# A residual block on 8 cores: the first weight transfers regrouped, four transposes moved, six transfers of 8 blocks

## The edit

Pieces and transfers are cut another way. The two h blocks that come between the v blocks (one piece, one transfer) become two pieces and two transfers. The later six h blocks (three pieces of two) arrived as a transfer of four blocks and one of six, the six with c's first four blocks; now each piece up to b's last is a transfer of its own. The transfers of 8 blocks, four of them (blocks 64 to 95), become six (64 to 111). Of x's eight transposes on TensorE, which all stood behind v's first half, two go ahead of the first h piece, two into the middle of the second h piece, and four stay. The order of the DMA issues is adapted.

```diff
...
 
 def pieces():
 
-    out = [Piece("v", 0, 0, 0, 1), Piece("v", 0, 0, 1, 1), Piece("h", 0, 0, 0, 2), Piece("v", 0, 0, 2, 1), Piece("v", 0, 0, 3, 1)]
+    out = [Piece("v", 0, 0, 0, 1), Piece("v", 0, 0, 1, 1), Piece("h", 0, 0, 0, 1), Piece("h", 0, 0, 1, 1), Piece("v", 0, 0, 2, 1), Piece("v", 0, 0, 3, 1)]
     out += [Piece("v", 0, 0, k0, 2) for k0 in range(JB, KB, 2)]
     out += [Piece("h", 0, 0, k0, 2) for k0 in range(2, KB, 2)]
     for kind in IN_ORDER[2:]:
...
 
 
 TRANSFER_BLOCKS = 4
-LONG_TRANSFERS = range(64, 96)
+LONG_TRANSFERS = range(64, 112)
 SHORT_TRANSFERS = 20
 
 
 def transfers():
 
-    out = [range(n, n + 1) for n in range(V_END + 1)]
-    out += [range(V_END + 1, V_END + 3), range(V_END + 3, H_END + 2)]
-    first = H_END + 2
+    out = [range(n, n + 1) for n in range(B_END + 1)]
+    first = B_END + 1
     while first < len(PIECES):
         size = 2 * TRANSFER_BLOCKS if START[first] in LONG_TRANSFERS else TRANSFER_BLOCKS
         if BLOCKS - START[first] <= SHORT_TRANSFERS:
...
             sp.dma_start(front_and_raw[:, REST:FRONT + WIDE], head_in).then_inc(raw_landed[0], 16)
             load(1)
             load(2)
+            load(3)
 
             def load_x_t_rest(i):
                 at = slice((REST_PARTS[i].start - PAIR) * T, (REST_PARTS[i].stop - PAIR) * T)
                 sp.dma_start(front_and_raw[:, at], x_t_rest_in[:, at]).then_inc(x_t_rest_landed[i], 16)
 
             load_x_t_rest(0)
-            load(3)
             load(4)
+            load(V_HALF)
             load_x_t_rest(1)
-            for t in range(V_HALF + 1, TRANSFER_OF[H_END + 1] + 1):
+            for t in range(TRANSFER_OF[V_HALF] + 1, TRANSFER_OF[H_END + 1] + 1):
                 load(t)
             sp.dma_start(pool_map_head[:, :], map_in).then_inc(pool_map_landed, 16)
             for t in range(TRANSFER_OF[H_END + 1] + 1, len(TRANSFERS)):
...
             act.wait_ge(consts_ready, 2)
             nc.scalar.activation(halo_t[:, :, 0:HALO], halo_scaled_t[:, :, :], ACT.Copy).then_inc(halo_hi_ready, 1)
             split_hi(2)
+            split_hi(3)
             activations_hi(0, REST_PARTS[0])
-            split_hi(3)
             split_hi(4)
+            split_hi(V_HALF)
             activations_hi(0, REST_PARTS[1])
-            split_hi(5)
+            split_hi(V_HALF + 1)
             split_hi(V_END)
 
             for n in range(V_END + 1, len(PIECES)):
...
             activations_lo(0, range(PAIR))
             split_lo(1)
             split_lo(2)
+            split_lo(3)
             activations_lo(0, REST_PARTS[0])
-            split_lo(3)
             split_lo(4)
+            split_lo(V_HALF)
             activations_lo(0, REST_PARTS[1])
-            split_lo(5)
+            split_lo(V_HALF + 1)
             split_lo(V_END)
 
             for n in range(V_END + 1, len(PIECES)):
...
                 pe.wait_ge(hid_ready, c + 1)
                 transpose_blocks(BANK_HID[c % 2], hid[:, c % 2, :], hid_transposed)
 
+            def transpose_x(blocks):
+                for k in blocks:
+                    done = nc.tensor.transpose(psum[BANK_ROWS[k // JB]][:, k % JB * P:(k % JB + 1) * P], x_t(k), ident[:, :])
+                    if k % JB == JB - 1:
+                        done.then_inc(rows_transposed, 1)
+
+            def transpose_x_rest(i):
+                pe.wait_ge(x_t_rest_landed[i], 16)
+                transpose_x(REST_PARTS[i])
+
+            pe.wait_ge(ident_ready, 1)
+            transpose_x(range(PAIR))
             for n in range(2, len(PIECES)):
                 p = PIECES[n]
                 if n == V_HALF + 1:
-
-                    pe.wait_ge(ident_ready, 1)
-                    for landed in x_t_rest_landed:
-                        pe.wait_ge(landed, 16)
-                    for k in range(KB):
-                        done = nc.tensor.transpose(psum[BANK_ROWS[k // JB]][:, k % JB * P:(k % JB + 1) * P], x_t(k),
-                                                   ident[:, :])
-                        if k % JB == JB - 1:
-                            done.then_inc(rows_transposed, 1)
+                    transpose_x_rest(1)
                 if p.kind == "ff1" and p.k0 == 0 and p.c >= 2:
                     pe.wait_ge(hid_ready, p.c - 1)
                 if n == V_END + 1:
...
                     pe.wait_ge(halo_summed, 1)
                     nc.tensor.matmul(psum[BANK_HALO_SQUARES][0:2 * HALO, 0:1], halo_sums[:, :, :].rearrange("p i t -> p (i t)"),
                                      ones[:, 0:1], start=True, stop=True).then_inc(halo_squares_added, 1)
-                if n == B_END + 1:
+                if n == 3:
+                    products(n, lambda: transpose_x_rest(0), 2)
+                    halo_products(n).then_inc(piece_done, 1)
+                elif n == B_END + 1:
                     products(n, transpose_b, 8).then_inc(piece_done, 1)
                 elif n == OUT_END[1]:
                     products(n, lambda: transpose_stream(0), 6).then_inc(piece_done, 1)
```

## The computation

```python
xn = rmsnorm(x, norm_mix_g)
h, b, c, v = split(xn @ w_in)                    # 512 columns each
y_conv = b * causal_conv3(c * h, conv_w)
y_pool = grouped_linear(trailing_means(v, windows=(2, 4, 8, 16)) - v, pool_w) * pool_scale
x = x + concat(y_conv, y_pool) @ w_out
xn = rmsnorm(x, norm_mlp_g)
x = x + square(relu(xn @ w_ff1)) @ w_ff2
return rmsnorm(x, norm_final_g)
```

## The kernel as it stood

| | |
|---|---|
| time, median of 3 runs (lowest, highest) | 160.31 us (160.1, 160.63) |
| the profiled execution's own time | 160.48 us |
| its span on the slowest core (all cores) | 158.6 us (157.4 to 158.6) |
| TensorE busy in matmuls | 148.9 us, 94% |
| VectorE, ScalarE busy | 127.8 us (81%), 116.7 us (74%) |
| DMA | 47.77 MB, mean 301 GB/s |
| TensorE in the stretch 16 to 25 us | busy 8.19 of 9.00 us |
| TensorE in the stretch 25 to 45 us | busy 20.00 of 20.00 us |
| the DMA engines' share in the stretch 16 to 25 us, and in 112 to 135 us | 1.00, 1.00 |

### Profiler output for the unedited kernel

The page is one execution under the profiler, slowest core; times in us unless marked ns, Lnnn a source line. Parts: engine busy times, 40 slices in busy tenths (PEclk is TensorE's granted clock), DMA queues, the critical chain, the costliest instruction groups (busy, mean ns, idle before and its releaser), DMA issues.

```text
span 158.6 us, 2607 instructions; the slowest of 8 cores (157.4 to 158.6 us)
## 1 busy us (share of the span) xinstructions
PE 148.9 (94%) x710; PEld 122.1 (77%) x710; DVE 127.8 (81%) x154; ACT 116.7 (74%) x151; POOL 11.8 (7%) x26
## 2 busy tenths in 40 slices
PE   6989989999999999999999999999999999999930
PEld 6758856888878888788888888888888888889820
DVE  0657476978888989999996996999896689999852
ACT  3377258699798929598789959797786899797331
POOL 4384006000000000000000000000000000000020
PEclk9999999999999999999999999999999999999997
DMA  5899999999999999999999999999999999992003
GB/s 145 222 301 333 328 319 352 345 347 329 353 333 341 351 355 331 351 351 331 335 312 353 333 331 314 327 353 314 351 335 331 353 354 329 333 343 101 0 0 132
DMA packets 8077, 47.77 MB, mean 301 GB/s; under 512 B 896, under 2 KB 1280, under 8 KB 3968
## 3 DMA queue, kind: packets, MB, share of 16 engines
q1 hardware_dynamic: 7920, 47.35, 89.0%
q10 hardware_dynamic: 144, 0.26, 0.4%
HBM read 47.09 MB, written 0.52 MB: 300 GB/s over the span
## 4 chain that ended last, share of the span: by engine, by line
PE 80%; DMA 9%; DVE 3%; SPq 3%; ACT 2%; issue 1%; DVEq 0%; ACTq 0%
PE bank L804 67%; DMA raw<-weights 9%; PE bank L819 3%; PE bank L861 3%; SPq L344 2%; PE bank L852 2%; PE bank L855 2%; ACT w_hi L427 1%; DVE x_rows L615 1%; DVE w_lo L544 1%; SPq L352 1%; PE bank L888 1%; PE bank L897 1%; PE bank L886 1%; PE bank L917 1%
## 5 line engine op out<-in xcount | busy, mean ns | idle before, releaser
L544 DVE TENSOR_TENSOR w_lo<-raw,w_hi 128x1024 fp32r<-128x1024 f32 (+2 forms) x79 | 103.1, 1344 | 17.2 <-ACT w_hi L427 16.4
L427 ACT ACTIVATE w_hi<-raw 128x1024 fp32r<-128x1024 f32 (+2 forms) x79 | 87.3, 1149 | 15.2 <-DMA raw<-weights 12.8
L804 PE MATMUL bank<-w_hi,xt_hi 128*128 128x512 f32 x104 | 32.9, 406 | 0.9 <-ACT w_hi L427 0.9
L804 PE MATMUL bank<-w_lo,xt_hi 128*128 128x512 f32 x104 | 31.9, 396 | 0.7 <-DVE w_lo L544 0.6
L804 PE MATMUL bank<-w_hi,xt_lo 128*128 128x512 f32 x104 | 31.3, 391 | 0.0
L804 PEld LDWEIGHTS bank<-w_lo,xt_hi 128*128 128x128 f32 x104 | 19.1, 188 | 6.8 <-issue 3.0
L804 PEld LDWEIGHTS bank<-w_hi,xt_lo 128*128 128x128 f32 x104 | 19.5, 188 | 4.3
L804 PEld LDWEIGHTS bank<-w_hi,xt_hi 128*128 128x128 f32 x104 | 18.6, 190 | 5.0 <-issue 1.9
L804 PE MATMUL bank<-w_lo,left_hi 128*128 128x512 f32 x64 | 19.4, 391 | 0.0
L804 PE MATMUL bank<-w_hi,left_hi 128*128 128x512 f32 x64 | 19.3, 392 | 0.0
L804 PE MATMUL bank<-w_hi,left_lo 128*128 128x512 f32 x64 | 19.2, 392 | 0.0
(11 more groups left out here) (105 smaller groups left out, 106.0 us busy)
## 6 DMA issues: line engine op xcount, KB each, us to landing
raw<-weights SPq DMA_DIRECT2D x27, 1024.0 KB, 19.6
raw<-weights SPq DMA_DIRECT2D x4, 2048.0 KB, 15.4
raw<-weights SPq DMA_DIRECT2D x12, 512.0 KB, 20.1
raw<-weights SPq DMA_DIRECT2D x1, 1536.0 KB, 17.4
raw<-weights SPq DMA_DIRECT2D x5, 256.0 KB, 7.6
raw<-head SPq DMA_DIRECT2D x1, 480.0 KB, 3.7
pool_map_head_sb<-pool_map_head SPq DMA_DIRECT2D x1, 320.0 KB, 17.6
raw<-x_t_rest SPq DMA_DIRECT2D x1, 256.0 KB, 8.4
```

The source lines that it names most:

```text
L427: nc.scalar.activation(w_hi[:, in_split(n)], raw[:, in_raw(n, n + 1)], ACT.Copy).then_inc(w_hi_ready, 1)
L544: nc.vector.tensor_tensor(w_lo[:, in_split(n)], raw[:, in_raw(n, n + 1)], w_hi[:, in_split(n)].bitcast(F32), ALU.subtract).then_inc(w_lo_r ...
L804: done = nc.tensor.matmul(target(p), stationary, moving, start=first and i == 0, stop=last and i == 3 * p.nk - 1)
```

## On the chip

The edit hardly moved the run time (+0.44%).

| | before | after |
|---|---|---|
| time, median of 21 runs | 160.35 us | 161.33 us |
| lowest run | 159.8 us | 160.39 us |
| ratio, with its 95% interval | | 1.0044 (1.0027 to 1.0062): slower |
| spans of the cores in the profiled execution | 157.4 to 158.6 us | 157.8 to 158.7 us |

The loss by the ratio is 0.44% of 160.35 us, 0.7 us.

What follows compares the result with a forecast made beforehand. Bound taken: TensorE, without pause from 25 us to the tail, waiting before that for weights from full DMA engines. A front gain capped at 1.3 us, less 0.1 for smaller packets, took 160.31 to 159.1 us, range 158.5 to 160.0.

Steps and rivals of the forecast that it cites:

- by my count some 0.5 us of margin is left, so they cost nothing: Long transfers bring blocks 96 and 104 about 3 us later; 0.5 us of margin remains, so no cost and no gain.
- the front's lead: TensorE's earlier passage through v and h, capped after z and counted as 1.3 us, less 0.1 for smaller packets.
- the DMA engines are full: Ahead of 25 us TensorE waits for weights with DMA saturated; from there to the tail it works without a pause.
- The gain in the front: In v and h: the pass at 24.98 us starts near 23.4, a gain there of 1.6 to 1.8 us.
- The cap at z: z is ready at 43.06 us whatever TensorE does, its transposes stand at 44.60: no more than 1.5 us stays.
- The transposes in the waits: Four of x's eight transposes, 0.52 us, fit into TensorE's waits in the front; most of the early gain is given back.
- The way to the other side: Transfers of 8 blocks land too late for TensorE running ahead, stalling it 2 us: 161.1 us; chance of slower 0.05.

## Review

### Why the prediction was wrong

The change was forecast to bring 1.2 us (159.1 us), and it cost 0.7 us. Of the 1.9 us between, some 0.6 us are two long transfers that were put at nothing, and some 1.3 us are a gain of the front that was smaller than counted and did not reach the end.

**The main cause of the loss: the transfers of 8 blocks for blocks 96 to 111 land too late.** With those two long transfers cut into fours again and all else of the change kept, the ratio to the kernel before fell from 1.0044 to 1.0007, 0.6 us. The long transfers alone, put into the kernel before, made it take 1.0026 of its time (1.0007 to 1.0046). With fours that were issued no sooner than the eights (blocks 96 to 99 at 73.2 us instead of 70.2) the ratio stayed at 1.0007, so it is not the issue but the landing: ScalarE may touch the first block only when the eighth is there, as the kernel waits for the full count of the transfer's semaphore. The Trainium skill ("DMA: Bandwidth & Descriptors", "Why a DMA increments its semaphore by 16 and not by 1") says that only the full count means that all data has landed. The traces agree: on one core blocks 104 to 107, as a transfer of their own, were in use at 94.22 us, and as a part of eight at 97.17.

**The first step that failed: "by my count some 0.5 us of margin is left, so they cost nothing".** The prediction had the blocks land about 3 us later, and that was nearly right: over the eight cores blocks 96 to 99 landed at 87.1 us before and 90.8 after, blocks 104 to 107 at 93.6 and 97.1. What was wrong was the margin. I read it from the page's core, the slowest; that is the core on which TensorE comes last to each block. Before, TensorE's transposes ahead of block 104 stood at 100.06 us on that core, at 98.69 to 99.43 us on the other seven, 0.6 to 1.4 us sooner, so a margin of 0.5 us there is none elsewhere, if the weights land at the same time on all. With the long transfers put into the kernel before, it came out nearly so: the core last at block 88 and one other lost nothing up to block 120, the other six 0.3 to 0.8 us. In the changed kernel, where TensorE runs ahead, all eight lost 0.8 to 1.6 us. The queue of work behind the late data counts too, and the prediction did not price it. On one core (core 3) VectorE had, before and after, four low parts, a transposition and one more low part to do:

```profile
96.34 4.63 DVE L544 TENSOR_TENSOR w_lo<-raw,w_hi 128x1024 fp32r<-128x1024 f32 x4 [0.78 <-ACT w_hi L427]
100.89 1.24 DVE L683 STREAM_TRANSPOSE mixer<-raw 128x1024 f32<-128x1024 f32 x1
102.05 1.18 DVE L544 TENSOR_TENSOR w_lo<-raw,w_hi 128x1024 fp32r<-128x1024 f32 x1
```

That was before; after:

```profile
98.40 4.63 DVE L545 TENSOR_TENSOR w_lo<-raw,w_hi 128x1024 fp32r<-128x1024 f32 x4 [1.87 <-PE bank L806]
102.95 1.24 DVE L685 STREAM_TRANSPOSE mixer<-raw 128x1024 f32<-128x1024 f32 x1
104.11 1.18 DVE L545 TENSOR_TENSOR w_lo<-raw,w_hi 128x1024 fp32r<-128x1024 f32 x1
```

The whole queue is 2.06 us later, and TensorE, on the same core, has to wait at block 112, which is in no long transfer:

```profile
104.43 0.61 PE L806 MATMUL bank<-w_hi,left_hi 128*128 128x512 f32 x2
105.44 0.70 PE L806 MATMUL bank<-w_lo,left_hi 128*128 128x512 f32 x2 [0.40 <-DVE w_lo L545]
```

Two passes that follow each other in 0.46 us elsewhere are 1.01 us apart here. (The wait ahead of VectorE's 98.40 is put down to TensorE in that row; by what happens before it, it is w_hi, which ScalarE began at 97.17 us.)

**The second step that failed: the front's lead was carried to the end undiminished.** The time was worked out as 160.31 us less the lead, as if TensorE, once ahead, stayed ahead. With the long transfers cut back to four, TensorE was 0.65 us ahead at block 88, and still the kernel took 160.52 us, 1.0007 (0.9983 to 1.0031) of the kernel before; the mean span of the eight cores was 157.77 us, against 157.78. TensorE comes sooner, but the weights do not: blocks 120 to 123 landed at 106.3 us before and at 106.6 us in this kernel. From block 88 to the end it needs 63.73 us in its trace, and the kernel before 63.33. This is the bound that the prediction named only for the front ("the DMA engines are full"), though their share was 1.00 from 112 to 135 us, too. With 16 of the 176 blocks left out of the stream (on another chip, in both kernels alike) both need 63.2 to 63.3 us from block 88 on, and the changed one took 160.14 us against 160.66; the mean span of its cores was 0.47 us shorter (0.3 to 0.6). So the lead is lost to weights that land too late for it: the pair of runs shows it on its chip, and on the first chip the landing times and the trace speak for it. A smaller part may come from the slowest of the eight cores: with four long transfers its span was 158.69 us, against 158.47, while the mean did not change, but this difference is within the noise.

**The gain in the front: the right kind, too large.** It was put at 1.6 to 1.8 us by 24 us, and at 1.3 us after z. Over the eight cores TensorE was 0.98 us ahead at the small matmul behind h's products (25.70 us before, 24.72 after), 0.87 at z's transposes, and 0.70 at b's and at block 88. The forecast was read on a core that was 0.85 us behind the mean at that matmul and had three waits, of 0.34, 0.16 and 0.31 us, of which three other cores showed none and the other four one each. The first two:

```profile
20.82 0.70 PE L804 MATMUL bank<-w_hi,xt_hi 128*128 128x512 f32 x2 [0.34 <-ACT w_hi L427]
22.14 0.70 PE L804 MATMUL bank<-w_lo,xt_hi 128*128 128x512 f32 x2 [0.16 <-DVE w_lo L544]
```

The cap at z was there, as forecast, and tighter: z was ready at 42.82 us before and 42.57 after (means), and before its transposes stood 0.97 us behind it on the average core, not 1.5 us as on the core that was read. After, four of the eight had them 0.15 to 0.18 us behind z. At b's, one core waits 0.26 us for ScalarE.

**The transposes in the waits: of 0.52 us that they free, most was said to be given back.** All of it was: with the transposes together again and the regrouping kept, TensorE stood at block 88 at 87.21 us, against 87.23.

**The way to the other side that the prediction named was the one that came about:** long transfers that land too late for a TensorE that runs ahead. It was given 2 us of stall, and it was 1.2 us (11.36 us for blocks 88 to 103 and 11.37 us for blocks 104 to 119 became 11.81 and 12.12). That its 161.1 us is near the measured time is in part luck: the stall was smaller than said, and so was the lead that it was taken from. The chance given to slower, 0.05, was far too small for a step that rested on a margin of 0.5 us read on one core.

### What to carry to other kernels

Before a change lets one engine run ahead, find the distance between the landing of each later transfer and its first use, on the core that is furthest ahead and not on the slowest. In a stream that keeps the DMA engines full, do not count a lead as gained before that distance is known: here the weights landed when they had before, and a lead of 0.65 us was gone at the end. A larger transfer holds its first blocks back until its last has landed, here by 3.5 to 3.7 us for eight blocks instead of four: lengthen transfers only where they land early by more than that. Where a change has a part that gains and a part that can lose, price the loss by the queue of work behind the late data, too.

### What the runs showed of the hardware

- Longer transfers were not faster. On core 3, over the stretches 64 to 90 and 90 to 112 us, in which blocks 96 to 111 arrive, the columns being the length, the busy times (and counts) of PE, PEld, DVE, ACT and POOL, the granted clock, the DMA share and GB/s; first the changed kernel, then the same with four long transfers:

```profile
64.00:90.00 26.00, 26.00 (x122) 21.50 (x121) 22.92 (x20) 19.94 (x24) 0.00 (x0) 1.00 1.01 329
90.00:112.00 22.00, 21.49 (x96) 16.41 (x95) 18.54 (x20) 20.15 (x27) 0.00 (x0) 1.00 0.98 336
```

```profile
64.00:90.00 26.00, 26.00 (x122) 21.52 (x121) 23.02 (x20) 21.56 (x27) 0.00 (x0) 1.00 0.99 331
90.00:112.00 22.00, 22.00 (x103) 18.20 (x102) 21.03 (x23) 18.72 (x24) 0.00 (x0) 1.00 0.99 337
```

  The Trainium skill ("Perfetto Trace Analysis", "DMA Optimizations") holds that larger DMAs use the memory's bandwidth better, with 2 KB made 4 or 8 KB as its example. Between 1 MB and 2 MB no gain shows here. The Trainium skill (in the same section) says that splitting DMAs may help if the DMA engines are generally idle. Here it helped by 0.6 us with the engines at a share of 0.99, and the measurement decides.
- A later issue did not delay the landing while the DMA engines were full: issued at 73.2 us instead of 70.2, blocks 96 to 99 landed at 87.1 us, against 87.5 (means over the cores, one execution each).
- Two chips differ: the same kernel took 160.37 us on one and 162.92 us on the other, and with 16 of 176 blocks not fetched it took 160.66 us on the second. I had not expected a kernel whose TensorE shows no pause behind the front on one chip to take 2 us more on another. No trace of the unchanged kernel was taken there, so where it lost them is open.
